# Score matmuls taken group by group, and contractions over 32 rows, in a gated linear recurrence kernel

**Profiler page.** The page is one execution under the profiler, slowest core; times in us unless marked ns, Lnnn a source line. Parts: engine busy times, 40 slices in busy tenths (PEclk is TensorE's granted clock), DMA queues, the critical chain, the costliest instruction groups (busy, mean ns, idle before and its releaser), DMA issues.

```text
span 1448.7 us, 21729 instructions
## 1 busy us (share of the span) xinstructions
PE 1418.7 (98%) x8068; PEld 1388.9 (96%) x8068; DVE 899.0 (62%) x1517; ACT 692.3 (48%) x1021; POOL 241.2 (17%) x227
## 2 busy tenths in 40 slices
PE   6999999999999999999999999999999999999996
PEld 5999999999999999999999999999999999999996
DVE  6767644568775446678744557877445687774444
ACT  5656433454654344556643435556334454553332
POOL 1102122110120211101212110112220210130002
PEclk9999999999999999999999999999999999999999
DMA  6322443334235333342263333423533444335337
GB/s 174 106 88 88 151 165 115 111 121 150 74 102 198 115 116 115 107 149 88 88 211 116 117 104 117 134 89 107 206 116 102 131 149 131 102 117 164 117 103 89
DMA packets 53936, 179.12 MB, mean 124 GB/s; under 512 B 13888, under 2 KB 14144, under 8 KB 52160
## 3 DMA queue, kind: packets, MB, share of 16 engines
q1 hardware_dynamic: 53824, 177.64, 39.3%
HBM read 166.46 MB, written 11.16 MB: 123 GB/s over the span
## 4 chain that ended last, share of the span: by engine, by line
PE 89%; DVE 6%; ACT 2%; issue 2%; DMA 0%; DVEq 0%; SPq 0%; ACTq 0%
PE Z L402 27%; PE Z L404 27%; PE Z L403 26%; ACT whi L646 1%; PE B L498 1%; PE B L436 1%; PE B L448 1%; PE B L538 1%; DVE h_b L867 1%; DVE s_all L950 1%; DVE dq L890 1%; DVE wlo L837 1%; DVE dprev L888 1%; PE B L528 1%; PE B L461 1%
## 5 line engine op out<-in xcount | busy, mean ns | idle before, releaser
L837 DVE TENSOR_TENSOR wlo<-wraw,whi 128x1024 fp32r<-128x1024 f32 x280 | 368.0, 1314 | 424.9 <-ACT whi L646 424.6
L402 PE MATMUL Z<-hhi,whi 128*128 128x416 f32 x1584 | 565.8, 357 | 1.6 <-DVE wlo L837 1.2
L404 PE MATMUL Z<-hhi,wlo 128*128 128x416 f32 x1584 | 557.7, 352 | 0.0
L403 PE MATMUL Z<-hlo,whi 128*128 128x416 f32 x1584 | 553.9, 350 | 0.0
L646 ACT ACTIVATE whi<-wraw 128x1024 fp32r<-128x1024 f32 x280 | 295.9, 1057 | 491.2 <-PE Z L404 469.4
L402 PEld LDWEIGHTS Z<-hhi,whi 128*128 128x128 f32 x1584 | 297.4, 188 | 7.7 <-issue 4.2
L403 PEld LDWEIGHTS Z<-hlo,whi 128*128 128x128 f32 x1584 | 298.0, 188 | 5.6 <-issue 1.9
L404 PEld LDWEIGHTS Z<-hhi,wlo 128*128 128x128 f32 x1584 | 297.2, 188 | 2.5
L404 PE MATMUL Z<-yhi,wlo 128*128 128x416 f32 x320 | 113.0, 353 | 0.0
L402 PE MATMUL Z<-mhi,whi 128*128 128x416 f32 x320 | 112.6, 352 | 0.0
L402 PE MATMUL Z<-yhi,whi 128*128 128x416 f32 x320 | 112.1, 350 | 0.0
(11 more groups left out here) (218 smaller groups left out, 1638.0 us busy)
## 6 DMA issues: line engine op xcount, KB each, us to landing
wraw<-w_all SPq DMA_DIRECT2D x280, 512.0 KB, 3.5
xres<-xT SPq DMA_DIRECT2D x5, 1664.0 KB, 7.0
xin<-xT SPq DMA_DIRECT2D x4, 1664.0 KB, 7.2
yT<-xres SPq DMA_DIRECT2D x4, 1664.0 KB, 6.3
s<-s_in SPq DMA_DIRECT2D x4, 512.0 KB, 5.2
ss_out<-snew SPq DMA_DIRECT2D x4, 512.0 KB, 5.1
xin<-xT SPq DMA_DIRECT2D x4, 416.0 KB, 4.7
yT<-xres SPq DMA_DIRECT2D x3, 416.0 KB, 2.5
```

Source lines behind the costliest of these rows:

```text
L402: pe.matmul(out, wh, xh, start=first, stop=False)
L403: pe.matmul(out, wh, xl, start=False, stop=False)
L404: return pe.matmul(out, wl, xh, start=False, stop=final)
L837: dve.tensor_tensor(wlo[n % RING][:], wraw[n % RAW][:], whi[n % RING][:].bitcast(F32), ALU.subtract).then_inc(wlo_made, 1)
```

**Starting point.**

- median of three runs: 1453.17 us
- lowest run, which is the profiled one: 1450.45 us
- its span in the trace: 1448.7 us
- TensorE busy: 1418.7 us, 8068 matmul passes
- DVE busy: 899.0 us
- ACT busy: 692.3 us
- GpSimd busy: 241.2 us

**Computes.**

```python
def step(S, blk):
    qb, kb, vb, gb = blk
    b = jnp.cumsum(gb, axis=2)
    ref = b[:, :, C // 2:C // 2 + 1]
    b_last = b[:, :, C - 1:C]
    scores = jnp.einsum('bhtd,bhsd->bhts', qb * jnp.exp(b - ref), kb * jnp.exp(ref - b))
    scores = jnp.where(causal, scores, 0.0)
    o = (jnp.einsum('bhts,bhsv->bhtv', scores, vb)
         + jnp.einsum('bhtd,bhdv->bhtv', qb * jnp.exp(b), S))
    S = (jnp.exp(b_last[:, :, 0])[..., None] * S
         + jnp.einsum('bhsd,bhsv->bhdv', kb * jnp.exp(b_last - b), vb))
    return S, o
```

**Patch.** The loop over g in the score stretch now holds all matmuls of a group (L436, L442 twice, L448), where before each kind had its own loop; L444 comes last and signals `sc_done`. The matmuls at L463, L503 and L531 read only partitions 0 to 31 of their operands, and contract over 32 rows. The memsets of `ktm[:, 3]`, `vtm[:, 3]` and both `vms` are gone, and the count `ZEROED` falls from 11 to 7.

```diff
--- before.py
+++ after.py
@@ -95,7 +95,7 @@
 Y_ORDER = [k for _, k in sorted([(4 * h + 13, h) for h in range(H)]
                                 + [(s + 0.5, 4 + g) for s, g in MIX_SLOT.items()])]
 MASKS = 18
-ZEROED = 11
+ZEROED = 7
 LN_EXP = "natural_log_exp_and_others"
 LB_STEPS = 8
 KJ = 8
@@ -434,20 +434,18 @@
                         for g in range(NG):
                             c = slice(g * P, (g + 1) * P)
                             pe.matmul(B4[:, c], e2[:, c], e1[:, c], start=True, stop=True)
-
-                        for g in range(NG):
                             for j in (0, 2):
+
                                 at = g * P + j * CHUNK
                                 c = slice(at + CHUNK, at + 2 * CHUNK)
                                 pe.matmul(B4[j * CHUNK:(j + 1) * CHUNK, c], e4[:, at:at + CHUNK], q2[h % 2][:, c],
                                           start=True, stop=True)
-                        pe.matmul(B4[0:SAMPLE, PT:T], e2[:, PT:T], e1[:, PT:T], start=True, stop=True)
-
-                        for g in range(NG):
+
                             c = slice(g * P + 2 * CHUNK, (g + 1) * P)
-                            mm = pe.matmul(B4[0:2 * CHUNK, c], kj2[:, g].rearrange("p j n -> p (j n)"),
-                                           q23[:, g].rearrange("p j n -> p (j n)"), start=True, stop=True)
-                        mm.then_inc(sc_done, 1)
+                            pe.matmul(B4[0:2 * CHUNK, c], kj2[:, g].rearrange("p j n -> p (j n)"),
+                                      q23[:, g].rearrange("p j n -> p (j n)"), start=True, stop=True)
+                        pe.matmul(B4[0:SAMPLE, PT:T], e2[:, PT:T], e1[:, PT:T], start=True,
+                                  stop=True).then_inc(sc_done, 1)
                     if s == base + 8:
 
 
@@ -460,7 +458,8 @@
                         for g in range(NG):
                             mm = pe.matmul(B6[:, g * P:(g + 1) * P], ktm[:, g, :], vtm[:, g, :], start=True, stop=True)
                         if not last:
-                            mm = pe.matmul(B6[:, 3 * P:4 * P], ktm[:, 3, :], vtm[:, 3, :], start=True, stop=True)
+                            mm = pe.matmul(B6[:, 3 * P:4 * P], ktm[0:CHUNK, 3, :], vtm[0:CHUNK, 3, :], start=True,
+                                           stop=True)
                         mm.then_inc(p_done, 1)
                         if last:
                             pe.wait_ge(vms_made, 2 * h + 1)
@@ -500,7 +499,7 @@
 
             def sample_products(bank, v):
 
-                pe.matmul(bank[:], ktm[:, 3, :], v[:], start=True, stop=True).then_inc(p_done, 1)
+                pe.matmul(bank[:], ktm[0:SAMPLE, 3, :], v[0:SAMPLE], start=True, stop=True).then_inc(p_done, 1)
 
             def y_squares(t, last):
 
@@ -527,8 +526,8 @@
                     c = slice(g * P, (g + 1) * P)
                     pe.matmul(B5[:, c], vtm[:, g, :], at_sb[:, c], start=(g == 0), stop=False,
                               skip_group_check=True)
-                a3 = ats[:] if last else at_sb[:, PT:T]
-                pe.matmul(B5[:, PT:T], vtm[:, 3, :], a3, start=False, stop=False,
+                a3 = ats[0:SAMPLE, :] if last else at_sb[0:SAMPLE, PT:T]
+                pe.matmul(B5[:, PT:T], vtm[0:SAMPLE, 3, :], a3, start=False, stop=False,
                           skip_group_check=True)
 
                 pe.wait_ge(s_made, s_value(t, last, h, NG - 1))
@@ -1156,7 +1155,7 @@
                                              scalar=cst[:, C_FG + j:C_FG + j + 1], in1=yrs[:], op0=ALU.mult,
                                              op1=ALU.mult).then_inc(y_made, 1)
 
-            zero = [ext[:, :, 0:BUF], carry[:], at_sb[:], ats[:], dprev[:], ktm[:, 3, :], vtm[:, 3, :], vms[0][:], vms[1][:]]
+            zero = [ext[:, :, 0:BUF], carry[:], at_sb[:], ats[:], dprev[:]]
             for z in zero:
                 dve.memset(z, 0.0).then_inc(zeroed, 1)
             dve.memset(eps_t[:], EPS).then_inc(zeroed, 1)
```

**Outcome.** Slower: a run takes 2.3% more time than it did.

The changed kernel takes 1485.9 us (median; 1484.0 to 1486.6), the kernel before 1453.6 beside it: ratio 1.0229, interval 1.0215 to 1.0243. It is slower by 2.3%; the forecast was 1481.9, that is 2.2% above the lowest run of before (1450.45). One of the four executions of the kernel before took 4996.2 us; it is left out of the ratio, and nothing on record shows why it was so long.

The account below looks back on a forecast made before the run. TensorE's instruction list was taken as the bound (busy 98%): +21.4 us score order, +15.8 contractions over 32 rows, -5.8 recovered from a stall, +31.4 on 1450.45, so 1481.9 us. The range was 1471 to 1488.

Parts of the forecast that it names:

- A full clock in one trace: Behind the score stretches: granted clock 1.00 over 1189.6 to 1194.8 us, set against a halved clock (about 1530, chance 0.03).

Follow-up runs that it names:

- e6: The kernel before with only the last tile's sample products contracting over 32 rows instead of 128: 1456.8 us, ratio 1.0039.
- e4: The kernel before with each 64-column score correction done as two 32-column matmuls side by side, in the old order: 1447.4 us, ratio 0.9972.

**What to carry to other kernels.**

Count the changes of shape in TensorE's list (output width and rows in use), and not only its passes: here one costs 0.12 to 0.21 us, as much as one or two 128-column passes (only the 32-column transposes of L499 stand between wider ones without such a price), so small matmuls belong sorted by shape, and a contraction over 32 rows set alone between full ones costs about 0.3 to 0.4 us more, where leaving out the zeros saved nothing. Before pricing an addition, look for a stall that it will fall into, and then ask whether the stall can be had for nothing. A full clock in one trace is no proof of margin: look at the granted clock and the time of all executions, and at the stretch with the smallest matmuls.

**What the runs showed of the hardware that I had not expected.**

- The granted clock can halve although the profile shows TensorE busy throughout. Eight 512-column matmuls (16 passes) over 32 rows in place of 128, in an otherwise unchanged kernel, came with four halvings in one execution (e6, two stretches of 3.3 us and two of 6.7 us shown at 0.50). The Trainium skill (TensorE: Matmul & The Clock Gate, Part 1) ties the grant to how busy the array was before. Whether the rows in use or the borders around these matmuls made the difference is not shown.
- Two 32-column matmuls in different quarters of the columns take as long as one of 64 columns (e4: 0.49 us for all of them either way, with the border behind them), and they can start before the 32-column work ahead of them is through.
